# Layer 3's softmax attention in head pairs, interleaved with the units of the first gate; inputs and output in the chip's layout

**Trace summary.** The page is one execution under the profiler, slowest core; times in us unless marked ns, Lnnn a source line. Parts: engine busy times, 40 slices in busy tenths (PEclk is TensorE's granted clock), DMA queues, the critical chain, the costliest instruction groups (busy, mean ns, idle before and its releaser), DMA issues.

```text
span 3188.9 us, 38472 instructions
## 1 busy us (share of the span) xinstructions
PE 3019.6 (95%) x15009; PEld 2417.7 (76%) x15009; DVE 1220.5 (38%) x2249; ACT 1177.4 (37%) x1564; POOL 1186.4 (37%) x514
## 2 busy tenths in 40 slices
PE   8998998999989999998898999979989998999999
PEld 6765866888878888886866888858856876888887
DVE  2556327442432332335417443349143034232222
ACT  3565434322343343433434322363452234222222
POOL 3221523444433322231523444433232443444443
PEclk9999999999999999999999999988966999999999
DMA  4202412333342222211321333222211233343442
GB/s 136 67 27 67 132 53 66 94 104 93 108 124 80 67 72 75 67 54 61 124 67 53 104 94 92 85 64 70 76 35 48 77 101 89 117 119 99 122 112 83
DMA packets 366624, 269.30 MB, mean 84 GB/s; under 512 B 13328, under 2 KB 358851, under 8 KB 366476
## 3 DMA queue, kind: packets, MB, share of 16 engines
q1 hardware_dynamic: 366412, 267.14, 28.0%
q10 hardware_dynamic: 64, 0.10, 0.0%
HBM read 265.01 MB, written 6.39 MB: 85 GB/s over the span
## 4 chain that ended last, share of the span: by engine, by line
issue 46%; PE 35%; POOL 17%; ACT 1%; DVE 1%; POOLq 0%; DMA 0%; ACTq 0%; DVEq 0%; SPq 0%
POOL wl L592 11%; PE ps L1760 10%; PE ps L1761 10%; PE ps L1762 10%; POOL wl L590 6%; PE ps L2170 1%; PE ps L2187 1%; PE ps L1756 1%; PE ps L2091 0%; PE ps L2136 0%; PE ps L2159 0%; DVE X L1367 0%; POOLq L597 0%; PE ps L2074 0%; ACT X L826 0%
## 5 line engine op out<-in xcount | busy, mean ns | idle before, releaser
L590 POOL TENSOR_TENSOR wl<-raw,wh 128x1024 fp32r<-128x1024 f32 (+1 forms) x239 | 563.3, 2357 | 1902.8 <-ACT wh L632 1902.8
L1760 PE MATMUL ps<-xh,wh 128*128 128x512 f32 x2192 | 874.0, 399 | 48.5 <-issue 34.8
L1761 PE MATMUL ps<-xh,wl 128*128 128x512 f32 x2192 | 860.4, 392 | 0.0
L1762 PE MATMUL ps<-xl,wh 128*128 128x512 f32 x2192 | 859.7, 392 | 0.0
L632 ACT ACTIVATE wh<-raw 128x2048 fp32r<-128x2048 f32 (+1 forms) x239 | 450.6, 1886 | 901.6 <-PE ps L1762 859.2
L592 POOL TENSOR_TENSOR wl<-raw,wh 128x1024 fp32r<-128x1024 f32 (+1 forms) x239 | 605.8, 2535 | 0.0
L1760 PEld LDWEIGHTS ps<-xh,wh 128*128 128x128 f32 x2192 | 415.4, 190 | 164.3 <-issue 68.7
L1762 PEld LDWEIGHTS ps<-xl,wh 128*128 128x128 f32 x2192 | 415.4, 189 | 88.9
L1761 PEld LDWEIGHTS ps<-xh,wl 128*128 128x128 f32 x2192 | 415.9, 190 | 82.5
L1760 PE MATMUL ps<-ah,wh 128*128 128x512 f32 x864 | 340.0, 393 | 4.8 <-DVE X L1367 2.9
L1762 PE MATMUL ps<-al,wh 128*128 128x512 f32 x864 | 336.4, 389 | 0.0
(11 more groups left out here) (324 smaller groups left out, 3416.6 us busy)
## 6 DMA issues: line engine op xcount, KB each, us to landing
raw<-in_ffn_w_in SPq DMA_DIRECT2D x88, 512.0 KB, 5.0
raw<-in_dil_w_qkv SPq DMA_DIRECT2D x72, 512.0 KB, 4.6
raw<-in_w_in SPq DMA_DIRECT2D x42, 512.0 KB, 4.5
raw<-in_xatt_w_kv SPq DMA_DIRECT2D x32, 512.0 KB, 4.0
raw<-in_ffn_w_out SPq DMA_DIRECT2D x32, 512.0 KB, 4.1
raw<-in_w_gate SPq DMA_DIRECT2D x32, 512.0 KB, 5.0
raw<-in_w_up SPq DMA_DIRECT2D x32, 512.0 KB, 6.1
raw<-in_w_down SPq DMA_DIRECT2D x32, 512.0 KB, 4.5
```

What stands on the lines that cost most here:

```text
L590: pool.tensor_tensor(wl[:, s, 0:4, 0:n], raw[:, s, 0:4, 0:n], wh[:, s, 0:4, 0:n].bitcast(F32), ALU.subtract)
L1760: pe.matmul(dst, stat_h, mov_h, start=first, stop=False)
L1761: pe.matmul(dst, stat_l, mov_h, start=False, stop=False)
L1762: return pe.matmul(dst, stat_h, mov_l, start=False, stop=last)
```

**Old kernel.**

| what | value |
|---|---|
| median of 3 runs | 3189.44 us (3189.18 to 3193.69) |
| the profiled execution's own time | 3190.67 us |
| its span | 3188.9 us |
| PE busy | 3019.6 us (95%) |
| PE loading weights | 2417.7 us (76%) |
| DVE busy | 1220.5 us (38%) |
| ACT busy | 1177.4 us (37%) |
| POOL busy | 1186.4 us (37%) |
| mean granted TensorE clock | 0.96 of full speed |
| share of the chain that ended last: issue / PE / POOL | 46% / 35% / 17% |

**Reference program.**

```python
def second_block(x, ...):
    hn = rms_norm_2(x, g_mix[l])
    proj = hn @ w_in[l]
    (qa, ka, va, ra, alr, qb, kb, vb, qi, ki, wi, gate_a, gate_b) = jnp.split(proj, split_points, axis=-1)
    ya = gla_mixer(qa, ka, va, ra, alr, w_alpha2[l], b_alpha[l], g_gla[l]) @ w_br_gla[l]
    qb, kb = rms_norm_2(qb, g_q[l]), rms_norm_2(kb, g_k[l])          # 8 heads of 64
    yb = dsa_mixer(qb, kb, vb, qi, ki, wi, rel_bias) @ w_br_att[l]
    mixed = jax.nn.sigmoid(gate_a) * ya + jax.nn.sigmoid(gate_b) * yb
    x = x + mixed @ w_out[l]
    x = x + hier_moe(rms_norm_2(x, g_ffn[l]), ...)

def dsa_mixer(...):            # for each head and block of rows
    logits = jnp.einsum('bqhd,bqkhd->bqhk', qb, k_sel) * (ATT_DH ** -0.5) + bias
    logits = jnp.where(valid, logits, -jnp.inf)
    p = jax.nn.softmax(logits, axis=-1)
    return jnp.einsum('bqhk,bqkhd->bqhd', p, v_sel)
```

**Modification.** The softmax attention goes in 16 steps, one for a pair of heads and a block of rows. In each step PE makes the scores of both heads of step n, the transposes of step n-2, a quarter of a unit of the first gate, and the values' product of step n-2; the last two steps take the first unit of the second gate. Bias, masked scores and exponentials share one buffer of four steps. The first gate is drained raw, by a copy, and its sigmoid is taken later, between the units of the second gate. The transfers of the bias lines are issued ahead of the first gate's weights, after the linear attention's outputs. Input, memory and parameters are rearranged on the host to the chip's layout and the output back, so PE's transposes of them (and ACT's copies of the output) are gone; the first weights are asked for ahead of the input, the input comes in four parts, and the output leaves in four parts as X is finished. A preload picks one table set of ACT that has both exp and ln at four places in the source. The removed lines of rewritten loops are left out below, as are the addresses of the tiles.

```diff
def l_e(n, hd):
             return l_e01[:, 2 * (n % 3) + hd] if n % 3 < 2 else l_e2[:, hd]
+        SHARED_STEPS = 4 * TT
+        def s_e(n, hd):
+            return s_e012[:, n % 4, hd] if n % 4 < 3 else s_e3[:, hd]
+        def s_z(p, hd):
+            return s_z13[hd][:] if p % 2 else s_z02[:, hd]
+        def i_m(i, a, b):
+            row = P * (i * (i + 1) // 2)
+            return i_mask_of[:, row + a:row + b]
@@ -404,32 +413,15 @@
                      (lambda s: raw[:, s, :, P:UC], w3[:, :, bass.ds(c1, P)]))
-            sp.dma_start(xrows[:], a["x"][0].rearrange("(t p) d -> p t d", p=P)).then_inc(x_in, 16)
-            sp.dma_start(const[:], a["const"].rearrange("p (n m) -> p n m", m=P)).then_inc(x_in, 16)
...
+            qkv = a["diff_w_qkv"][0]
+            square(Lin(0), qkv, 0)
+            for n in range(4):
+                sp.dma_start(X[:, 2 * n:2 * n + 2, :], a["x"][:, 2 * n:2 * n + 2, :]).then_inc(x_in[n], 16)
+            square(Lin(1), qkv, D)
...
+            sp.dma_start(par[:], a["params"]).then_inc(p_in, 16)
+            sp.dma_start(const[:], a["const"].rearrange("p (n m) -> p n m", m=P)).then_inc(const_in, 16)
...
@@ -508,21 +500,26 @@
                 square(Lin(U_KB + k), w_in, C_KB + k * UC)
             for k in range(2):
                 square(Lin(U_VB + k), w_in, C_VB + k * UC)
-            for k in range(2):
+            def line_bias(p):
+                if p >= 2:
+                    sp.wait_ge(s_bm, 8 * (p - 1))
+                for hd in range(2):
+                    z = zcopies[2 * p + hd:2 * p + hd + 1, :, :]
+                    shifted = bass.AP(tensor=z.tensor, offset=z.offset + P - 1, ap=[[1023, P], [1, T]])
+                    sp.dma_start(s_z(p, hd), shifted).then_inc(sz_in[p % 2], 16)
+            sp.wait_ge(zc_out, 16 * 8)
+            sp.wait_ge(g_o, TT)
+            for p in range(2):
+                line_bias(p)
+            for k in range(4):
                 square(Lin(U_GA + k), w_in, C_GA + k * UC)
...
+            line_bias(2)
+            square(Lin(U_GB), w_in, C_GB)
+            line_bias(3)
+            for k in range(1, 4):
+                square(Lin(U_GB + k), w_in, C_GB + k * UC)
...
@@ -574,10 +571,10 @@
                     u, (lambda s: raw[:, s, 0:h, :], w_down[:, e0:e0 + h, bass.ds((k * UC).v, UC)]),
                     (lambda s: raw[:, s, h:KC, :], w_down[:, e0 + h:e0 + 2 * h, bass.ds((k * UC).v, UC)])))
...
+            for k in range(4):
+                u = UNITS - 4 + k
+                sp.wait_ge(drained[u % 2], u // 2 * 2 + 2)
+                sp.dma_start(out[:, 2 * k:2 * k + 2, :], X[:, 2 * k:2 * k + 2, :]).then_inc(o_out, 16)
             sp.wait_ge(o_out, 64)
...
@@ -600,19 +597,23 @@
             lows(0, U_GA + 2)
...
+            for n in range(SHARED_STEPS):
+                p, i = n // TT, n % TT
+                w, z0 = P * (i + 1), ZC - P * i
+                if i == 0:
+                    pool.wait_ge(sz_in[p % 2], 32 * (p // 2) + 32)
+                if n == 0:
+                    pool.wait_ge(i_mask, TT)
+                    pool.wait_ge(g_ll, TT)
+                for hd in range(2):
+                    if n >= 4:
+                        pool.wait_ge(s_tr, 2 * (n - 4) + hd + 1)
+                    pool.tensor_tensor(s_e(n, hd)[:, 0:w], s_z(p, hd)[:, z0:z0 + w], i_m(i, 0, w), ALU.add
                                        ).then_inc(s_bm, 1)
-            lows(U_GA + 2, U_BR)
+                if n >= 5 and n % 4 == 1:
+                    low(Lin(U_GA + 2 + n // 4 - 1))
+            low(Lin(U_GB + 1))
+            lows(U_GB + 2, U_BR)
             lows(U_BR, U_OUT, P)
...
@@ -650,25 +651,27 @@
                 copy_half(u, 1, dst, func, scale)
+            def exp_and_ln():
+                act.preload_act_table_set("natural_log_exp_and_others")
+            exp_and_ln()
+            for c in range(KC):
+                act.wait_ge(x_in[c // 2], 16)
+                act.activation(xh[:, c], X[:, c], ACT.Copy).then_inc(xh_ready, 1)
+                if c == 1:
+                    high(Lin(0))
+            high(Lin(1))
-            act.wait_ge(par_s, 3)
+            act.wait_ge(p_in, 16)
             act.activation(subln8, par[:, 0, R_SUBLN:R_SUBLN + 1], ACT.Copy, scale=1 - LAMBDA_INIT).then_inc(par_s, 1)
...
+            def bias_line():
+                act.wait_ge(z_mm, 2)
+                for j in range(2):
+                    act.activation(zline[:, j * T:(j + 1) * T], ps[0:8, 5 + j], ACT.Copy).then_inc(z_cp, 1)
+                act.wait_ge(z_cp, 2)
+                act.dma_start(zscratch, zline[:]).then_inc(zs_out, 16)
...
             def memory(layer):
                 for b in range(4):
-                    act.wait_ge(mt_done, 4 * layer + b + 1)
-                    act.activation(mh[:, 2 * b:2 * b + 2, :], ps[:, 4 + b].rearrange("p (k t) -> p k t", k=2), ACT.Copy
+                    act.wait_ge(m_in, 16 * layer + 16)
+                    act.activation(mh[:, 2 * b:2 * b + 2, :], memory_in[:, 2 * b:2 * b + 2, :], ACT.Copy
                                    ).then_inc(mh_done, 1)
...
@@ -1101,39 +1109,51 @@
                 act.wait_ge(q_ln, n + 1)
                 act.activation(q_n4[:, n], q_n4[:, n], ACT.Exp, scale=-0.5).then_inc(q_ln, 1)
...
+            def shared_exp(n, hd):
+                w, m = P * (n % TT + 1), n % 2
+                act.wait_ge(s_negm, 2 * n + hd + 1)
+                act.activation(s_e(n, hd)[:, 0:w], s_e(n, hd)[:, 0:w], ACT.Exp, bias=negm[:, hd, m:m + 1], scale=0.125,
+                               accum_out=sums[:, hd, m:m + 1]).then_inc(s_exp, 1)
+            def shared_copy(n, hd):
+                w = P * (n % TT + 1)
+                act.wait_ge(s_tr, 2 * n + hd + 1)
+                if n >= 1:
+                    act.wait_ge(s_pv, n)
+                act.activation(s_pt[:, hd, 0:w], ps[:, 6 + hd, 0:w], ACT.Copy).then_inc(s_ptr, 1)
+            def gate_raw(u, k, j):
+                done(u, j)
+                if j == 1:
+                    high(u + 2)
+                act.activation(gate_a[:, 2 * k + j], bank(j), ACT.Copy).then_inc(drained[slot_of(u)], 1)
+            def gate(u, k, halves=range(2)):
+                for j in halves:
                     done(u, j)
                     if j == 1:
...
+                        high(u + 2, P if u.base + 2 >= U_BR else UC)
+                    act.activation(gate_b[:, 2 * k + j], bank(j), ACT.Sigmoid).then_inc(drained[slot_of(u)], 1)
+            for n in range(SHARED_STEPS + 2):
+                for hd in range(2):
+                    if n >= 2:
+                        shared_copy(n - 2, hd)
+                    if n < SHARED_STEPS:
+                        shared_exp(n, hd)
+                if n >= TT + 2 and n % TT == 2:
+                    p = n // TT - 1
+                    act.wait_ge(s_pv, TT * p + TT)
+                    act.activation(sh[:, p], ps[:, 2 + p % 2], ACT.Copy).then_inc(s_hh, 1)
+                if n < SHARED_STEPS and n % 2:
+                    gate_raw(Lin(U_GA + n // 4), n // 4, n % 4 // 2)
+            act.wait_ge(s_pv, SHARED_STEPS)
+            act.activation(sh[:, 3], ps[:, 3], ACT.Copy).then_inc(s_hh, 1)
+            for k in range(4):
+                gate(Lin(U_GB + k), k)
+                for j in range(2):
+                    act.wait_ge(drained[(U_GA + k) % 2], (U_GA + k) // 2 * 2 + j + 1)
+                    act.activation(gate_a[:, 2 * k + j], gate_a[:, 2 * k + j], ACT.Sigmoid).then_inc(gated, 1)
             def branch(u, k, n=P):
...
@@ -1189,11 +1210,6 @@
                     over(act, u0, PART_EXPERTS, lambda u, k: expert(u, k + e0))
                 over(act, u0 + PART_EXPERTS, 4, skip)
...
@@ -1583,34 +1599,43 @@
                 x, row = ((s_q, R_GQ), (s_k, R_GK))[n // 4]
                 dve.scalar_tensor_tensor(out=x[:, n % 4], in0=x[:, n % 4], scalar=par[:, 0, row:row + 1],
                                          in1=q_n4[:, n // 4, n % 4], op0=ALU.mult, op1=ALU.mult).then_inc(q_n, 1)
...
+            def shared_score(n, hd):
+                w, m = P * (n % TT + 1), n % 2
+                dve.wait_ge(s_qk, 2 * n + hd + 1)
+                dve.wait_ge(s_bm, 2 * n + hd + 1)
+                dve.memset(idle, 0.0)
+                dve.tensor_tensor_reduce(s_e(n, hd)[:, 0:w], ps[:, 4 + hd, 0:w], s_e(n, hd)[:, 0:w], 1.0, TAKEN,
+                                         ALU.add, ALU.max, accum_out=mx[:, hd, m:m + 1]).then_inc(s_scored, 1)
+                own(s_scored, 2 * n + hd + 1)
+                dve.tensor_scalar(negm[:, hd, m:m + 1], mx[:, hd, m:m + 1], -0.125, None, ALU.mult).then_inc(s_negm, 1)
+            def shared_scale(n, hd):
+                w, m = P * (n % TT + 1), n % 2
+                dve.wait_ge(s_exp, 2 * n + hd + 1)
+                dve.reciprocal(rec[:, hd, m:m + 1], sums[:, hd, m:m + 1]).then_inc(s_rec, 1)
+                own(s_rec, 2 * n + hd + 1)
```

(161 more changed lines are left out.)

155 lines of the change are left out of this document (23 added, 132 removed).

**Predicted.** PE was taken to set the pace, at half speed in the softmax attention. Attention 52, start 9, end 8, tables 10 and memory and bias 6 sum to 85 us off, so 3104 us, 8 times in 10 between 3072 and 3136.

**Outcome.** New time over old: 0.9712, so faster.

The changed kernel takes 3098.86 us (median of 4 runs, 3096.84 to 3102.68) where the kernel before takes 3189.45 us (3189.18 to 3193.69): ratio 0.9712, 95% interval 0.9697 to 0.9726, or 90.6 us less. The profiled execution has a span of 3095.0 us, 93.9 us less than the 3188.9 us of before.

The account below looks back on a forecast made before the run.

Parts of the forecast that it names:

- The attention leaves half speed: Layer 3's softmax attention: PE's work halves with the clock, 105 to about 52 us; with gates 192 becomes about 140 us.
- The start: Kernel start: with weights asked for first, the first weight product begins near 16 instead of 25.05 us, 9 us earlier.
- The end: Last 16.9 us, transposes and copies of the output: output leaving as X is finished saves about 8 us.
- The tables: Normalizations: eight table loads between ln and exp, 1.28 us each; about 10 us with the linear attention's loads partly hidden.
- Memory and the wait for the bias transfer: The memory's transposes and the wait for the bias transfer, not sized by the rows: a guess of 6 us.
- The rival, a clock that stays at 1.2 GHz: Mixed attention steps: four gate units cost 87 instead of 43.5 us, nothing overlaps; near 3200 us; slower given 0.03.

**Why the prediction was right, and which terms were off.**

The main cause of the 90.6 us is layer 3's softmax attention with the gates: from its first score to the first product of the branches it took 194.5 us before and 129.5 us after, 65.0 of the 93.9 us by which the span is shorter. There TensorE's granted clock went from 0.50 and 0.52 to 0.93 and 1.00, and, which the forecast had not counted, the products of two heads now run at the same time; that second cause alone is 16 us. Forecast were 3104 us, between 3072 and 3136; 3098.86 came. The terms, one by one:

**The attention leaves half speed: right.** The forecast was that PE's work of 105 us at a granted clock of 0.50 and 0.52 becomes about 52 us, so that attention and gates take 140 us. The windows after show 0.93 and 1.00. The size of the halving is seen best in the changed kernel with no two heads' products next to each other, which keeps that clock: it took 145.2 us for the stretch. Take off 88 us for the eight gate units and 3 us for what still ran at half speed, and 54 us of attention are left, where the forecast had 52.

**What it left out: two heads at once, 16 us.** With the heads' products next to each other, 129.5 - 88 - 3 = 38 us of attention are left. A score uses 64 of the array's 128 rows and a product with the values 64 of its columns; the two heads of a pair lie on different halves. After the change two scores of 512 keys take 1.13 us together; with transposes put between them each takes 1.12 us, and that kernel, at the same granted clock, takes 3115.4 instead of 3099.7 us. The forecast read the pairs as an order of loops and multiplied by the clock alone. The Trainium skill (TensorEngine Tiling (Array Packing), Theoretical Speedup) gives up to 2x where one of the dimensions is at most 64. The scores here agree (2.24 us for two in sequence, 1.13 together); the products with the values reach 1.58 / 1.09 = 1.45. The trace of before had already shown it, in the attention of the first layer, where two such scores on different halves stand next to each other at the full clock:

```profile
82.93 1.13 PE L1857 MATMUL ps<-d_k,d_q 64*128 64x512 f32 x4
```

That is the same 1.13 us for two; the forecast took from this window the clock alone.

**The quarters are not the whole reason for the clock.** The forecast gave the full speed to the dense gate units that go between the steps of the attention in quarters. With the quarters moved behind the attention the kernel takes 3119.75 us: 20 us more, not the 38 that a whole attention at half speed would cost. The clock there is 0.68 and 0.82. Without quarters and with no two heads' products next to each other (no neighbours) it takes 3142.5 us, and the stretch 170.5 us, still 24 less than before, with about 58 us at half speed instead of 105. Counted in one order from the kernel before, the 65 us are 24 for the new loop, 25 for the quarters (170.5 to 145.2) and 16 for the neighbours (145.2 to 129.5). Counted in the other order the neighbours are worth 20 (170.5 to 150.2) and the quarters 21 (150.2 to 129.5), so the two shares are good to some 5 us.

How the new loop gains its 24 us is not settled. Half of the 47 us less at half speed is 23.5 us, which would be the whole of it. But this sum leaves out that PE was idle for 2.6 of 105 us in the old loop's attention and for 11.7 of 84 us in the new one's without quarters and neighbours. And the same sum does not carry over to the kernel without quarters but with neighbours: its attention of 62.2 us, less half of the 31 us at half speed, leaves 47 us and not 38, and PE was idle there for 15.7 us. So the quarters do two things, they lift the clock and they fill PE's waits, and no run takes these apart. Nor is it known why the old loop, whose PE was hardly ever idle, stayed at half speed while the new one without quarters rose in places: the two differ in the grouping and order of transposes and products and in the buffers.

**The start: the first product right, then a part given back.** Forecast 9 us; the first weight product begins 8.4 us sooner (25.05 to 16.64 us). But the line of biases, which had been made ahead of it, now stands between the third weight unit and the first scores and holds PE for 3.1 us (52.37 to 55.47). The forecast had left it out of the sum.

**The end: right.** 8 us forecast, 7.0 measured (10.7 to 3.7 us from the last update of X to the end).

**The tables: too small by about half, and right in the normalizations by luck.** The forecast had 10 us for normalizations and linear attention, from eight loads of 1.28 us. Adding only the preloads to the kernel before gave 3174.1 beside 3194.9 us, 15 to 26 us by the interval; taking only them out of the changed kernel cost 24.5 us, some 3 of them a late weight and the lower clock behind it. In the eight normalizations DVE had waited 29.0 us for ACT's exponential, and with the preloads alone it waits 18.6: 10.4 us less, the forecast's figure. But it is made up in another way, for there are two loads in each of the eight and not one. In four of them DVE subtracts the mean from four chunks meanwhile (2.47 us) and had waited only 0.22 us for ACT, so that next to nothing was to be had; in the other four the wait fell by 1.4 to 2.7 us. What failed is what the term left out or put at next to nothing: the sixteen loads in the first attention, on an ACT that looked far from busy (with the preloads alone the time from the first product to the first update of X is 5.5 us shorter), and the loads of the linear attention (5.3 us less from the last update of layer 2 to the first score, one normalization included).

**Memory and the wait for the bias transfer: a guess of 6, little found.** The stretch from the first to the last update of X in the first output projection, which contains the transposes of the first memory, is 35.60 us before and 35.17 after. The wait for the bias was there: POOL's first sum came 11.53 us after POOL had run dry.

```profile
2345.23 3.31 POOL L613 TENSOR_TENSOR s_b<-s_z,i_m 128x128 f32<-128x128 f32 x4 [11.53 <-DMA s_z<-z_copies]
```

For most of that time PE waited for the normalized keys in any case; DVE then waited 1.36 us for POOL and PE 2.05 us for DVE. In the changed kernel POOL never waits for that transfer. So some 2 us were to be had, and they lie within the 65.

So the sum came out (85 forecast, 90.6 measured) with the largest term 13 us too small and the smaller ones off in both directions: outside the stretch 33 us were forecast and 29 measured. Part of the closeness is luck: what the forecast had counted came to about 74 us, for with no two heads' products next to each other the kernel took 3115.4 us, and the overlap that it had not counted brought the rest. The rival, a clock that stays at 1.2 GHz so that mixed gate units would cost twice, was refuted by the windows (0.93 and 1.00).

**What to carry to other kernels.**

Read the granted clock by stage first: a stretch in which PE is busy throughout may run at half its speed, as this attention did for 105 us. Dense products that wait for nothing else, mixed in between, brought it to the full clock here and were worth 21 to 25 us. Two products that use half of the array's rows or columns each should be issued next to each other on different halves; transposes put between two scores cost the whole gain of those two. Look for such pairs in the trace at hand before forecasting: their time is there to be read. A table load is to be priced by what waits behind it at that moment, and the surest price is a kernel with the preloads alone.

**What the runs showed that was not expected.**

The same products of the same heads, without any dense work between, were granted 0.50 to 0.52 in the old loop and 0.50, 0.66 and 0.77 in the new one without quarters: the new loop moved the clock without dense work, and what in it did so is open. Neighbouring heads cut the scores to one half, but the products with the values only to 0.69 (1.09 / 1.58 us for 16 records). And a longer wait cost more than itself once: behind 2.57 us of waiting for a weight PE went on at the full clock, behind 3.00 us for the same weight in the kernel without preloads at a mean of 0.82, and the next 61 matmuls took 2.7 us more.
